# Latent attention: one query tile in each turn of the head loop, between the transposes and the values

## The chip, the cores and the metric

The kernel runs on one core of a Trainium2 chip. The metric is the device time of one execution in microseconds (us); the median of three runs of the kernel before is 1960.85 us. The engines are TensorE (PE, the matmuls, with PEld for its weight loads), VectorE (DVE), ScalarE (ACT), GpSimd (POOL) and SyncE (SP), which issues the weight loads. Matmuls write to PSUM, which has eight banks here.

## The reference

A model of three blocks over 512 positions of width 1024: a pooling and convolution mixer, an attention with latent keys and values, a third mixer, with a cross attention to a memory and a feed-forward part behind each of the first two. The change lies in the latent attention alone:

```python
def mla_attention(h, cos, sin, w_dq_dkv, q_norm_g, w_uq, kv_norm_g, w_ukv, w_o):
    c = h @ w_dq_dkv
    cq, ckv, k_pe = jnp.split(c, [Q_LORA, Q_LORA + KV_LORA], axis=-1)
    q = (rmsnorm(cq, q_norm_g) @ w_uq).reshape(b, t, MLA_HEADS, QK_NOPE + QK_ROPE)
    q_pe = apply_rope(q[..., QK_NOPE:], cos, sin)
    kv = (rmsnorm(ckv, kv_norm_g) @ w_ukv)          # k_nope and v of every head
    # per head: s = q . k * scale, causal mask, softmax, o = p @ v
    return o @ w_o
```

There are 16 heads; a head's query has 96 elements (64 and 32 rotated ones), its value 64; `q` comes from 384 latent elements.

## The kernel before

Each engine has its own program, in which the work stands in a written order; engines meet at semaphores, and an instruction that waits holds up everything behind it on its engine. All projections are done in three matmuls for each product, with weights and activations split into a high and a low part. Weights come in slabs: SP loads a slab into one of two raw buffers, ACT writes its high part (`w_hi`, two buffers), DVE the low part (`w_lo`, two buffers, line 1582, called by `split`), and PE uses both. The query projection has eight slabs of 576 columns, one for two heads; the slab behind them is the first of the output projection, with 2048 columns.

The latent attention works on the keys transposed (`lk`, named mla_k), the values (`lv`, mla_v) and a ring of four query buffers (`lq`, mla_q, head h in buffer h % 4). The head loop has 17 turns, h = 0 to 16; a turn is even or odd as its h is. In PE's program a turn holds:

- `scores(h)`: four blocks of 128 queries against 128, 256, 384 and 512 keys, with a small matmul behind each that adds the causal mask;
- in an even turn up to h = 12, `queries`: the two query tiles of heads h + 2 and h + 3, 18 matmuls (9 for a tile);
- `turn(h - 1)`: ten transposes of the softmax weights of the head before (line 1076), in four groups of 4, 3, 2 and 1;
- `values(h - 1)`: four products with the values, which are summed in bank 7.

The score blocks and the groups of transposes take three PSUM banks (4, 5, 6) in one fixed rotation (`LQ_SEQ`, `lq_place`): each waits until the one three places before it has been read. So the third group of a turn's transposes waits for the exponential of the fourth score block of the same turn (`lexp_done`), and the fourth for DVE's copy of the first group (`lt_done`). Query tiles go to banks 0 to 3.

DVE's program in a turn: the four maxima of `scores(h)` (line 1971), the reciprocal of the sums (line 1975), in an even turn the low half of the next slab (`split`), then in an even turn the query tile of head h + 2 (line 1958 scales it out of PSUM, line 1962 shuffles the rotated part for POOL), the four copies of the transposed weights (line 1985, into the single buffer `lpT`, mla_pT), in every second turn the low part of two finished heads (`h_lo`), and in an odd turn the query tile of head h + 2. ACT does the four exponentials, in an even turn the high half of the slab, then scales the weights by the reciprocals. POOL rotates the 32 elements of each query (lines 746 to 748).

Behind the head loop come the output projection (`mla_o`) and the second cross attention.

Of the kernel before, what the change touches and what calls it, by code (L numbers as in the profile page):

```python
# [32 lines left out]
MH = 16  # L33
NOPE, ROPE, VD = 64, 32, 64
QL, KVL = 384, 256
QKD = NOPE + ROPE
# [62 lines left out]
TILE0 = {}  # L99
# [30 lines left out]
SPLIT0 = {}  # L130
# [6 lines left out]
def build(nc, ins, out):  # L137
# [9 lines left out]
    with ctx:  # L147
# [12 lines left out]
        def sb(name, shape, dt=f32):  # L160
            here = top[0]
            top[0] += size(shape)
            return at(name, shape, here, dt)

        x = sb("x", [P, DT, T])
        h_hi = sb("h_hi", [P, DT, T], f32r)
        h_lo = sb("h_lo", [P, DT, T], f32r)
# [79 lines left out]
        cq_hi = put("cq_hi", [P, 3, T], f32r)  # L247
        cq_lo = put("cq_lo", [P, 3, T], f32r)
# [46 lines left out]
        bank = [ctx.enter_context(nc.psum_tensor(f"bank{i}", [P, T], f32)) for i in range(8)]  # L295
        stat = bank[7]

        def sem(name):
            return ctx.enter_context(nc.semaphore(name))
# [31 lines left out]
        split_lo = sem("split_lo")  # L331
# [73 lines left out]
        lo_hi = sem("lo_hi")  # L405
        lo_lo = sem("lo_lo")
# [69 lines left out]
        def free_before(stage, tile):  # L476

            return TILE0[stage] + tile - 3
# [291 lines left out]
        def _(pe):  # L770
            def mm(o, w, v, start, stop, **kw):
                return nc.tensor.matmul(o, w, v, start=start, stop=stop, **kw)  # L772

            def slab_tile(stage, n, tile, o, nk, weights, operand, ready=None, first=True, last=True, k0=0, inc=1,
                          inc_sem=None, shift=0, free=True):

                if free:
                    value = free_before(stage, tile) + shift
                    if not isinstance(shift, int) or value > 0:
                        pe.wait_ge(tile_free, value)
                for k in range(nk):
                    if ready is not None:
                        pe.wait_ge(ready[0], ready[1] + ready[2] * max(k + 1 - ready[3], 0) if len(ready) > 2
                                   else ready[1] + k + 1)
                    wh, wl = weights(k)
                    vh, vl = operand(k0 + k)  # L790
                    mm(o, wh, vh, first and k == 0, False)
                    mm(o, wh, vl, False, False)
                    m = mm(o, wl, vh, False, last and k == nk - 1)
                m.then_inc(inc_sem or slab_half, inc)
# [214 lines left out]
            for s, tiles in enumerate(([(0, 0, P), (1, P, P)], [(2, 0, P), (3, 64, 96)], [(4, 0, P), (5, P, P)])):  # L1009
                slab("dq", FIRST["dq"] + s, tiles, DT, 160 if s == 1 else 256, h_operand,  # L1010
                     ready=(split_lo, SPLIT0["mix1"]) if s == 0 else None)
                if s == 0:
                    stat_sum("mix1")
            for s in range(2):
                if s:
                    stat_sum("cq")
                n = FIRST["ukv"] + s
                pe.wait_ge(lo_done, splits_before(n) + 1)
                wh, wl = view(w_hi[n % 2], 2, 1024), view(w_lo[n % 2], 2, 1024)
                for i in range(12):  # L1020
                    tile = 12 * s + i
                    ready = (split_lo, SPLIT0["ckv"]) if tile == 0 else None
# [17 lines left out]
                                  lambda k: (ckv_hi[:, k, t * P:(t + 1) * P], ckv_lo[:, k, t * P:(t + 1) * P]),  # L1040
                                  lambda k: (vh[:, k], vl[:, k]), **last)

            def queries(pair):
                n = FIRST["uq"] + pair
                pe.wait_ge(lo_done, splits_before(n) + 1)
                wh, wl = view(w_hi[n % 2], 3, 192), view(w_lo[n % 2], 3, 192)
                for j in range(2):
                    slab_tile("uq", n, 2 * pair + j, bank[(TILE0["uq"] + 2 * pair + j) % 4][0:QKD, :], 3,
                              lambda k: (wh[:, k, j * QKD:(j + 1) * QKD], wl[:, k, j * QKD:(j + 1) * QKD]),
                              lambda k: (cq_hi[:, k, :], cq_lo[:, k, :]),  # L1050
                              ready=(split_lo, SPLIT0["cq"]) if pair + j == 0 else None)

            def lq_place(kind, h, j):
                r = LQ_AT[(kind, h, j)]
# [14 lines left out]
            def turn(h):  # L1069
                for j in range(NB):  # L1070
                    o = lq_place("T", h, j)
                    for i in range(j, NB):
                        if j == 0:
                            pe.wait_ge(lp_ready, 4 * h + i + 1)
                        c0 = QOFF[i] + j * P
                        m = nc.tensor.transpose(o[:, (i - j) * P:(i - j + 1) * P], lp[:, h % 2, c0:c0 + P], ident[:, :])  # L1076
                    m.then_inc(lt_ready, 1)

            def values(h):
                if h % 2 == 0:  # L1080
                    wait(pe, lo_lo, h // 2)
                r0 = (h % 2) * VD
                for j in range(NB):
                    pe.wait_ge(lt_done, 4 * h + j + 1)
                    m = mm(stat[r0:r0 + VD, j * P:], lv[:, j, h * VD:(h + 1) * VD], lpT[:, KOFF[j]:KOFF[j] + (NB - j) * P],
                           j == 0, j == NB - 1, skip_group_check=True)
                m.then_inc(lo_ready, 1)

            queries(0)
            pe.wait_ge(tile_free, TILE0["uq"])  # L1090
            pe.wait_ge(rope_ready, 1)
            for h in range(MH + 1):
                if h < MH:
                    scores(h)
                    if h % 2 == 0 and h // 2 + 1 < MH // 2:
                        queries(h // 2 + 1)
                if h:
                    turn(h - 1)
                    values(h - 1)
            linear("mla_o", (lo_lo, 0))  # L1100
            cross(1)
# [99 lines left out]
            for h in range(SWH + 2):  # L1201
# [10 lines left out]
                if h >= 2:  # L1212
                    e = h - 2
# [9 lines left out]
                if 1 <= h <= SWH:  # L1223
                    e = h - 1
# [11 lines left out]
            for s in range(4):  # L1236

                slab("w_out", FIRST["w_out"] + s, [(2 * s, 0, P), (2 * s + 1, P, P)], DT, 256, h_operand,
                     ready=(wo_lo, 2, 2, NB + 1) if s == 0 else None)
# [330 lines left out]
        def _(dve):  # L1570
# [10 lines left out]
            def low(lo_, v, hi):  # L1581
                return tt(lo_, v, hi.bitcast(f32), SUB)  # L1582
# [86 lines left out]
            for s in range(6):  # L1669
                n = FIRST["pc_in"] + s  # L1670
# [80 lines left out]
            def add_to_x(stage):  # L1751

                for s in range(4):
                    n = FIRST[stage] + s
                    split(n + 1)
                    for j in range(2):
                        i = 2 * s + j
                        dve.wait_ge(slab_half, 2 * n + 1 + j)
                        tt(x[:, i, :], x[:, i, :], bank[(TILE0[stage] + i) % 4][:, :], ADD).then_inc(tile_free, 1)  # L1759
# [137 lines left out]
            for s in range(3):  # L1897
                n = FIRST["dq"] + s
# [31 lines left out]
            for s in range(2):  # L1930
                n = FIRST["ukv"] + s
# [23 lines left out]
            def queries(h):  # L1955
                dve.wait_ge(slab_half, 2 * FIRST["uq"] + h + 1)
                wait(dve, ls_ready, 4 * (h - 3))
                stt(lq[0:QKD, h % 4, :], bank[(TILE0["uq"] + h) % 4][0:QKD, :], MLA_SCALE, rstd[0:QKD, :], MUL, MUL)\
                    .then_inc(tile_free, 1)
                dve.wait_ge(tile_free, TILE0["uq"] + h + 1)  # L1960
                wait(dve, q_ready, h - 1)
                nc.vector.stream_shuffle(lsh[h % 2][rr, :], lq[rr, h % 4, :], swap).then_inc(q_base, 1)
# [3 lines left out]
            for h in range(MH + 1):  # L1966
                e = h - 1
                if h < MH:
                    for i in range(NB):
                        dve.wait_ge(ls_ready, 4 * h + i + 1)  # L1970
                        nc.vector.tensor_reduce(nmax[:, h % 2, i:i + 1], bank[4 + LQ_AT[("S", h, i)] % 3][:, 0:(i + 1) * P],  # L1971
                                                AX.X, MAX, negate=True).then_inc(lmax_done, 1)
                    dve.wait_ge(lexp_done, 4 * h + 4)
                    wait(dve, lp_ready, 4 * (h - 1))
                    nc.vector.reciprocal(rinv[:, h % 2, :], rsum[:, h % 2, :]).then_inc(rinv_ready, 1)
                    if h % 2 == 0 and h // 2 + 2 <= MH // 2:
                        split(FIRST["uq"] + h // 2 + 2)
                    if h % 2 == 0 and h + 2 < MH:
                        queries(h + 2)
                if h:  # L1980
                    for j in range(NB):
                        dve.wait_ge(lt_ready, 4 * e + j + 1)
                        wait(dve, lo_ready, e)
                        n = (NB - j) * P
                        cp(lpT[:, KOFF[j]:KOFF[j] + n], bank[4 + LQ_AT[("T", e, j)] % 3][:, 0:n]).then_inc(lt_done, 1)  # L1985
                    if e % 2:
                        dve.wait_ge(lo_hi, e // 2 + 1)
                        low(h_lo[:, e // 2, :], stat[:, :], h_hi[:, e // 2, :]).then_inc(lo_lo, 1)
                if h % 2 and h + 2 < MH:
                    queries(h + 2)  # L1990
            add_to_x("mla_o")
            cross(1)
            dve.wait_ge(stat2_done, 2)
# [46 lines left out]
            n = FIRST["w_in"]  # L2040
# [52 lines left out]
            for h in range(SWH + 2):  # L2093
# [13 lines left out]
                if h >= 2:  # L2107
                    e = h - 2
# [8 lines left out]
                if 1 <= h <= SWH:  # L2117
                    e = h - 1
                    flat = wpT[:, :, :].rearrange("p a n -> p (a n)")
                    for b in range(2):  # L2120
                        dve.wait_ge(wt_ready, 2 * e + b + 1)
                        wait(dve, wo_ready, e)
                        n = 4 * P - b * P
# [6 lines left out]
                if h >= 2:  # L2130
                    e = h - 2
# [4 lines left out]
            for s in range(4):  # L2136
                n = FIRST["w_out"] + s
# [54 lines left out]
```

## Time and profile before

| | us |
|---|---|
| three runs: lowest, median, highest | 1959.42, 1960.85, 1965.22 |
| profiled execution | 1967.84 |
| its span | 1965.8 |
| PE busy | 1829.0 (93%) |
| DVE busy | 1088.9 (55%) |
| ACT busy | 668.7 (34%) |
| POOL busy | 214.9 (11%) |

The head loop of the latent attention begins at 882.13 us and the output projection at 1039.42 us of the span. In the timeline a row is one or several instructions of an engine that follow each other; the bracket gives the idle time of the engine before it and what released it. Matmuls overlap, so the duration of one in the row is longer than the distance to the next.

### The profile page before, as it was taken

To read this page: it belongs to the slowest core of one execution; us is meant where nothing else is said; L and a number is where in the kernel's file an instruction comes from. 1 tells how busy PE (TensorE), PEld (TensorE's weight loads), DVE (VectorE), ACT (ScalarE), POOL (GpSimd) and SP (SyncE) were. 2 spreads that over 40 slices of the span, in tenths; PEclk is the share of its full clock that TensorE was granted. 3 is DMA by queue.
4 is the path that set the end of the run, shared out by engine and by line. 5 is a ranking of instruction groups with operands and counts; after the bars stand their busy time and mean duration, and the time that the engine had idled before them with its cause. 6 is when DMAs were issued, how large, how long until landed. Compare 5 with 4: busy or idle time off the path is not lost.

```text
span 1965.8 us, 22201 instructions
## 1 busy us (share of the span) xinstructions
PE 1829.0 (93%) x8470; PEld 1423.1 (72%) x8470; DVE 1088.9 (55%) x1412; ACT 668.7 (34%) x988; POOL 214.9 (11%) x196
## 2 busy tenths in 40 slices
PE   5988899999999999889989999999999997999888
PEld 3785378677888888655547796778888885977667
DVE  6599754455555422765654554556555437354584
ACT  4221232333333212235542334243333112154462
POOL 1322030120000021124333000300000000000000
PEclk8999999999999999999999999999999998999989
DMA  5234522112332332100012250223233222312001
GB/s 160 86 114 145 192 86 86 43 65 86 107 103 89 102 96 83 62 18 19 28 43 79 93 166 28 86 85 101 92 106 100 83 95 65 107 49 65 22 1 64
DMA packets 156406, 162.11 MB, mean 82 GB/s; under 512 B 2902, under 2 KB 153871, under 8 KB 156335
## 3 DMA queue, kind: packets, MB, share of 16 engines
q1 hardware_dynamic: 155775, 160.44, 25.3%
q8 instruction: 48, 0.79, 0.2%
q0 software_dynamic: 240, 0.53, 0.2%
q14 instruction: 23, 0.19, 0.0%
q10 hardware_dynamic: 320, 0.16, 0.0%
HBM read 158.76 MB, written 2.10 MB: 82 GB/s over the span
## 4 chain that ended last, share of the span: by engine, by line
PE 81%; DVE 10%; issue 4%; ACT 2%; DMA 2%; POOL 1%; DVEq 0%; POOLq 0%; ACTq 0%
PE bank L772 80%; DMA w_raw<-in_w_ada_dram 1%; DVE cv L1665 1%; DVE w_lo L1582 1%; DVE h_lo L1608 1%; DVE rstd L1600 1%; ACT h_hi L1261 1%; DVE mla_pT L1985 1%; ACT sw_p L1261 0%; ACT mla_p L1261 0%; DVE nmax L1971 0%; PE bank L1076 0%; ACT w_hi L1261 0%; DVE nmax L2104 0%; DVE sw_p L2101 0%
## 5 line engine op out<-in xcount | busy, mean ns | idle before, releaser
L772 PE MATMUL bank<-h_hi,w_hi 128*128 128x512 f32 (+1 forms) x1464 | 586.2, 400 | 46.1 <-DVE h_lo L1582 14.7
L772 PE MATMUL bank<-h_hi,w_lo 128*128 128x512 f32 (+1 forms) x1464 | 575.5, 393 | 0.0
L772 PE MATMUL bank<-h_lo,w_hi 128*128 128x512 f32 (+1 forms) x1464 | 575.4, 393 | 0.0
L1582 DVE TENSOR_TENSOR w_lo<-w_raw,w_hi 128x2048 fp32r<-128x2048 f32 (+2 forms) x144 | 327.3, 2273 | 272.3 <-ACT w_hi L1261 271.9
L1261 ACT ACTIVATE w_hi<-w_raw 128x2048 fp32r<-128x2048 f32 (+2 forms) x144 | 260.9, 1812 | 502.2 <-PE bank L772 493.6
L772 PEld LDWEIGHTS bank<-h_hi,w_hi 128*128 128x128 f32 (+1 forms) x1464 | 277.9, 190 | 127.4 <-issue 41.1
L772 PEld LDWEIGHTS bank<-h_lo,w_hi 128*128 128x128 f32 (+1 forms) x1464 | 278.6, 190 | 58.7 <-issue 2.9
L772 PEld LDWEIGHTS bank<-h_hi,w_lo 128*128 128x128 f32 (+1 forms) x1464 | 277.8, 190 | 59.5
L772 PE MATMUL bank<-g_hi,w_hi 128*128 128x512 f32 x352 | 136.9, 389 | 0.0
L772 PE MATMUL bank<-g_lo,w_hi 128*128 128x512 f32 x352 | 136.9, 389 | 0.0
L772 PE MATMUL bank<-g_hi,w_lo 128*128 128x512 f32 x352 | 136.9, 389 | 0.0
L1261 ACT ACTIVATE fb<-sq,prm 128x512 f32<-128x512 f32 x44 | 35.7, 816 | 165.7 <-DVE sq L1817 165.7
L1665 DVE SCALAR_TENSOR_TENSOR cv<-glu,prm,cv 128x512 f32<-128x512 f32 x120 | 87.4, 801 | 0.0
L1817 DVE TENSOR_TENSOR sq<-bank,rstd 128x512 f32<-128x512 f32 x44 | 30.1, 688 | 95.0 <-PE bank L772 94.7
L772 PEld LDWEIGHTS bank<-g_lo,w_hi 128*128 128x128 f32 x352 | 66.1, 188 | 13.8
L772 PEld LDWEIGHTS bank<-g_hi,w_hi 128*128 128x128 f32 x352 | 66.1, 188 | 13.7
L772 PEld LDWEIGHTS bank<-g_hi,w_lo 128*128 128x128 f32 x352 | 66.1, 188 | 13.7
L709 POOL TENSOR_TENSOR sq<-x 128x512 f32<-128x512 f32 x5 | 5.2, 1042 | 605.3 <-DVE x L1759 330.2
L1759 DVE TENSOR_TENSOR x<-x,bank 128x512 f32<-128x512 f32 x32 | 22.0, 688 | 76.8 <-PE bank L772 76.2
L1261 ACT ACTIVATE g_hi<-fb 128x512 f32 (+1 forms) x44 | 27.8, 632 | 103.5 <-DVE fb L1832 103.5
L711 POOL TENSOR_TENSOR sq<-x 128x512 f32<-128x512 f32 x35 | 39.0, 1114 | 160.5 <-DVE x L1759 88.4
L712 POOL TENSOR_TENSOR sq<-sq,sq 128x512 f32<-128x512 f32 x37 | 55.5, 1500 | 2.9
(318 smaller groups left out, 2458.5 us busy)
## 6 DMA issues: line engine op xcount, KB each, us to landing
w_raw<-in_ffn_w_up_dram SPq DMA_DIRECT2D x44, 1024.0 KB, 5.0
w_raw<-in_xa_wkv_dram SPq DMA_DIRECT2D x16, 1024.0 KB, 5.4
w_raw<-in_ffn_w_down_dram SPq DMA_DIRECT2D x16, 1024.0 KB, 5.1
w_raw<-in_w_in_dram SPq DMA_DIRECT2D x13, 1024.0 KB, 5.3
w_raw<-in_w_ada_dram SPq DMA_DIRECT2D x12, 1024.0 KB, 5.1
w_raw<-in_xa_wq_dram SPq DMA_DIRECT2D x8, 1024.0 KB, 5.1
w_raw<-in_xa_wo_dram SPq DMA_DIRECT2D x8, 1024.0 KB, 5.2
w_raw<-in_pc_w_in_dram SPq DMA_DIRECT2D x6, 1024.0 KB, 5.0
```

The costliest lines, as they stand in the source:

```text
L709: link(nc.gpsimd.tensor_tensor(acc, src(i), src(i), MUL))
L711: link(nc.gpsimd.tensor_tensor(tmp, src(i), src(i), MUL))
L712: m = nc.gpsimd.tensor_tensor(acc, acc, tmp, ADD)
L772: return nc.tensor.matmul(o, w, v, start=start, stop=stop, **kw)
L1261: return nc.scalar.activation(o, i, f, **kw)
L1582: return tt(lo_, v, hi.bitcast(f32), SUB)
L1600: link(nc.vector.reciprocal(r, r))
L1608: stt(lo_[:, i, :], src(i), param(g, o + i), hi[:, i, :].bitcast(f32), MUL, SUB).then_inc(split_lo, 1)
L1665: m = stt(o, src, w, o, MUL, ADD)
L1759: tt(x[:, i, :], x[:, i, :], bank[(TILE0[stage] + i) % 4][:, :], ADD).then_inc(tile_free, 1)
L1817: tt(sq[j][:, :], bank[(tile + j) % 4][:, :], rstd[:, :], MUL).then_inc(tile_free, 1)
L1985: cp(lpT[:, KOFF[j]:KOFF[j] + n], bank[4 + LQ_AT[("T", e, j)] % 3][:, 0:n]).then_inc(lt_done, 1)
```

## The change

The query tiles are no longer made in pairs. PE makes the tiles of heads 0 and 1 ahead of the loop as before, and in each turn h up to 13 the one tile of head h + 2, behind the transposes of head h - 1 and ahead of the values of head h - 1. DVE takes the tile of head h + 2 out of PSUM in every turn behind the copies of the transposed weights, in even turns too, and the low part of two finished heads follows behind it. ACT, POOL and SP keep their order.

```diff
--- before.py
+++ after.py
@@ -1040,15 +1040,15 @@
                                   lambda k: (ckv_hi[:, k, t * P:(t + 1) * P], ckv_lo[:, k, t * P:(t + 1) * P]),
                                   lambda k: (vh[:, k], vl[:, k]), **last)
 
-            def queries(pair):
+            def queries(h):
+                pair, j = h // 2, h % 2
                 n = FIRST["uq"] + pair
                 pe.wait_ge(lo_done, splits_before(n) + 1)
                 wh, wl = view(w_hi[n % 2], 3, 192), view(w_lo[n % 2], 3, 192)
-                for j in range(2):
-                    slab_tile("uq", n, 2 * pair + j, bank[(TILE0["uq"] + 2 * pair + j) % 4][0:QKD, :], 3,
-                              lambda k: (wh[:, k, j * QKD:(j + 1) * QKD], wl[:, k, j * QKD:(j + 1) * QKD]),
-                              lambda k: (cq_hi[:, k, :], cq_lo[:, k, :]),
-                              ready=(split_lo, SPLIT0["cq"]) if pair + j == 0 else None)
+                slab_tile("uq", n, h, bank[(TILE0["uq"] + h) % 4][0:QKD, :], 3,
+                          lambda k: (wh[:, k, j * QKD:(j + 1) * QKD], wl[:, k, j * QKD:(j + 1) * QKD]),
+                          lambda k: (cq_hi[:, k, :], cq_lo[:, k, :]),
+                          ready=(split_lo, SPLIT0["cq"]) if h == 0 else None)
 
             def lq_place(kind, h, j):
                 r = LQ_AT[(kind, h, j)]
@@ -1087,15 +1087,17 @@
                 m.then_inc(lo_ready, 1)
 
             queries(0)
+            queries(1)
             pe.wait_ge(tile_free, TILE0["uq"])
             pe.wait_ge(rope_ready, 1)
             for h in range(MH + 1):
                 if h < MH:
                     scores(h)
-                    if h % 2 == 0 and h // 2 + 1 < MH // 2:
-                        queries(h // 2 + 1)
                 if h:
                     turn(h - 1)
+                if h + 2 < MH:
+                    queries(h + 2)
+                if h:
                     values(h - 1)
             linear("mla_o", (lo_lo, 0))
             cross(1)
@@ -1975,19 +1977,17 @@
                     nc.vector.reciprocal(rinv[:, h % 2, :], rsum[:, h % 2, :]).then_inc(rinv_ready, 1)
                     if h % 2 == 0 and h // 2 + 2 <= MH // 2:
                         split(FIRST["uq"] + h // 2 + 2)
-                    if h % 2 == 0 and h + 2 < MH:
-                        queries(h + 2)
                 if h:
                     for j in range(NB):
                         dve.wait_ge(lt_ready, 4 * e + j + 1)
                         wait(dve, lo_ready, e)
                         n = (NB - j) * P
                         cp(lpT[:, KOFF[j]:KOFF[j] + n], bank[4 + LQ_AT[("T", e, j)] % 3][:, 0:n]).then_inc(lt_done, 1)
-                    if e % 2:
-                        dve.wait_ge(lo_hi, e // 2 + 1)
-                        low(h_lo[:, e // 2, :], stat[:, :], h_hi[:, e // 2, :]).then_inc(lo_lo, 1)
-                if h % 2 and h + 2 < MH:
+                if h + 2 < MH:
                     queries(h + 2)
+                if h and e % 2:
+                    dve.wait_ge(lo_hi, e // 2 + 1)
+                    low(h_lo[:, e // 2, :], stat[:, :], h_hi[:, e // 2, :]).then_inc(lo_lo, 1)
             add_to_x("mla_o")
             cross(1)
             dve.wait_ge(stat2_done, 2)
```

The first place is PE in an even turn. `mla_k,mla_q` are scores, `later_b` the mask, `cq_..` a query tile, `ident,mla_p` the transposes, `mla_pT,mla_v` the values; w_hi_55 is one of the two buffers of high weights. Before:

```order
L772 MATMUL bank<-mla_k,mla_q 128x512 [waits lexp_done]
L772 MATMUL bank<-later_b,ident_b 128x128
L772 MATMUL bank<-cq_hi,w_hi_55 96x512 [waits tile_free,lo_done]
...
L772 MATMUL bank<-cq_hi,w_hi_55 96x512 [waits tile_free]
...
L1076 MATMUL bank<-ident,mla_p 128x128 [waits lp_ready,lexp_done]
L1076 MATMUL bank<-ident,mla_p 128x128 [waits lp_ready] x3
L1076 MATMUL bank<-ident,mla_p 128x128 [waits lexp_done]
L1076 MATMUL bank<-ident,mla_p 128x128 x2
L1076 MATMUL bank<-ident,mla_p 128x128 [waits lexp_done]
L1076 MATMUL bank<-ident,mla_p 128x128
L1076 MATMUL bank<-ident,mla_p 128x128 [waits lt_done]
L772 MATMUL bank<-mla_pT,mla_v 64x512 [waits lt_done]
```

The same place on PE now:

```order
L772 MATMUL bank<-mla_k,mla_q 128x512 [waits lexp_done]
L772 MATMUL bank<-later_b,ident_b 128x128
L1076 MATMUL bank<-ident,mla_p 128x128 [waits lp_ready,lexp_done]
L1076 MATMUL bank<-ident,mla_p 128x128 [waits lp_ready] x3
L1076 MATMUL bank<-ident,mla_p 128x128 [waits lexp_done]
L1076 MATMUL bank<-ident,mla_p 128x128 x2
L1076 MATMUL bank<-ident,mla_p 128x128 [waits lexp_done]
L1076 MATMUL bank<-ident,mla_p 128x128
L1076 MATMUL bank<-ident,mla_p 128x128 [waits lt_done]
L772 MATMUL bank<-cq_hi,w_hi_54 96x512 [waits tile_free,lo_done]
...
L772 MATMUL bank<-mla_pT,mla_v 64x512 [waits lt_done]
```

The two query tiles of 18 matmuls that stood between the scores and the transposes are gone from there; one of them stands between the transposes and the values, the other in the next turn at the same place.

The second place is DVE in an even turn, from the reciprocal of the softmax sums; `w_lo` is the low half of the slab, `mla_q` and `sq` are the query tile, `mla_pT` the copies. Before:

```order
L1975 RECIPROCAL rinv<-rsum 128x4 [waits lp_ready,lexp_done]
L1582 TENSOR_TENSOR w_lo_57<-w_raw_53,w_hi_55 128x576 [waits hi_done]
L1958 SCALAR_TENSOR_TENSOR mla_q<-bank,rstd 96x512 [waits ls_ready,slab_half]
L1962 STREAM_SHUFFLE sq_61<-mla_q 32x512 [waits q_ready,tile_free]
L1985 COPY mla_pT<-bank 128x512 [waits lo_ready,lt_ready]
L1985 COPY mla_pT<-bank 128x384 [waits lo_ready,lt_ready]
L1985 COPY mla_pT<-bank 128x256 [waits lo_ready,lt_ready]
L1985 COPY mla_pT<-bank 128x128 [waits lo_ready,lt_ready]
L1582 TENSOR_TENSOR h_lo<-bank,h_hi 128x512 [waits lo_hi]
```

The same place on DVE now (its line numbers are two higher):

```order
L1977 RECIPROCAL rinv<-rsum 128x4 [waits lp_ready,lexp_done]
L1584 TENSOR_TENSOR w_lo_57<-w_raw_53,w_hi_55 128x576 [waits hi_done]
L1985 COPY mla_pT<-bank 128x512 [waits lo_ready,lt_ready]
L1985 COPY mla_pT<-bank 128x384 [waits lo_ready,lt_ready]
L1985 COPY mla_pT<-bank 128x256 [waits lo_ready,lt_ready]
L1985 COPY mla_pT<-bank 128x128 [waits lo_ready,lt_ready]
L1960 SCALAR_TENSOR_TENSOR mla_q<-bank,rstd 96x512 [waits ls_ready,slab_half]
L1964 STREAM_SHUFFLE sq_61<-mla_q 32x512 [waits q_ready,tile_free]
L1584 TENSOR_TENSOR h_lo<-bank,h_hi 128x512 [waits lo_hi]
```

The query tile moved behind the four copies; the low half of the slab stays ahead of them.

## Rows read from the trace of the kernel before

**Rows 1.** The page's chain of waits: share of the span by engine.

```profile
PE 81%; DVE 10%; issue 4%; ACT 2%; DMA 2%; POOL 1%; DVEq 0%; POOLq 0%; ACTq 0%
```

**Rows 2.** Timeline of PE, turns 6 and 7: start us, duration us, engine, line.

```profile
938.08 0.49 PE L772 MATMUL bank<-mla_k,mla_q 96*128 96x128 f32 x2
...
940.72 0.46 PE L772 MATMUL bank<-cq_hi,w_hi 128*96 128x512 f32 x1
...
944.93 1.14 PE L1076 MATMUL bank<-ident,mla_p 128*128 128x128 f32 x9
...
948.87 0.49 PE L772 MATMUL bank<-mla_k,mla_q 96*128 96x128 f32 x2
...
952.07 0.93 PE L1076 MATMUL bank<-ident,mla_p 128*128 128x128 f32 x7
953.82 0.44 PE L1076 MATMUL bank<-ident,mla_p 128*128 128x128 f32 x2 [0.83 <-ACT mla_p L1261]
954.63 0.33 PE L1076 MATMUL bank<-ident,mla_p 128*128 128x128 f32 x1 [0.37 <-DVE mla_pT L1985]
954.89 2.37 PE L772 MATMUL bank<-mla_pT,mla_v 128*64 128x512 f32 x8
957.18 0.49 PE L772 MATMUL bank<-mla_k,mla_q 96*128 96x128 f32 x2
```

**Rows 3.** Timeline of DVE in turns 6 and 7.

```profile
940.94 0.69 DVE L1971 TENSOR_REDUCE nmax<-bank 128x1 f32<-128x512 f32 x1 [0.41 <-PE bank L772]
...
943.05 0.76 DVE L1582 TENSOR_TENSOR w_lo<-w_raw,w_hi 128x576 fp32r<-128x576 f32 x1 [0.40 <-ACT w_hi L1261]
943.73 0.68 DVE L1958 SCALAR_TENSOR_TENSOR mla_q<-bank,rstd 96x512 f32<-96x512 f32 x1
...
952.26 0.69 DVE L1971 TENSOR_REDUCE nmax<-bank 128x1 f32<-128x512 f32 x1 [0.95 <-PE bank L772]
...
953.90 1.67 DVE L1985 COPY mla_pT<-bank 128x512 f32<-128x512 f32 x4
```

**Rows 4.** Timeline of PE: first row of turns 14 and 15.

```profile
1019.33 0.49 PE L772 MATMUL bank<-mla_k,mla_q 96*128 96x128 f32 x2
...
1027.11 0.49 PE L772 MATMUL bank<-mla_k,mla_q 96*128 96x128 f32 x2
```

**Rows 5.** Timeline of PE and DVE in turn 12.

```profile
995.38 0.49 PE L772 MATMUL bank<-mla_k,mla_q 96*128 96x128 f32 x2
...
1006.03 0.48 PE L1076 MATMUL bank<-ident,mla_p 128*128 128x128 f32 x1 [2.65 <-DVE mla_pT L1985]
1006.44 4.53 PE L772 MATMUL bank<-mla_pT,mla_v 128*64 128x512 f32 x8
...
1001.58 2.29 DVE L1582 TENSOR_TENSOR w_lo<-w_raw,w_hi 128x2048 fp32r<-128x2048 f32 x1 [1.62 <-ACT w_hi L1261]
```

**Rows 6.** Timeline of PE: second query tile of turn 0, first row of turn 2.

```profile
890.15 0.40 PE L772 MATMUL bank<-cq_hi,w_hi 128*96 128x512 f32 x1
...
899.89 0.49 PE L772 MATMUL bank<-mla_k,mla_q 96*128 96x128 f32 x2
```

**Rows 7.** One wait of PE, and stretches by engine; PEclk: granted clock.

```profile
288.49 0.47 PE L772 MATMUL bank<-h_hi,w_hi 128*128 128x512 f32 x1 [1.69 <-DVE h_lo L1608]
...
core 0: us, PE busy (x) PEld busy (x) DVE busy (x) ACT busy (x) POOL busy (x), PEclk, DMA share, GB/s
289.00:292.00 3.00, 1.86 (x7) 0.90 (x6) 3.00 (x3) 3.00 (x6) 1.86 (x2) 1.00 0.00 0
419.00:422.00 3.00, 2.61 (x6) 2.12 (x7) 3.00 (x6) 2.98 (x4) 0.00 (x0) 0.50 0.00 0
791.00:794.00 3.00, 2.50 (x6) 2.04 (x7) 3.00 (x5) 0.00 (x0) 0.00 (x0) 0.50 0.00 0
1259.00:1262.00 3.00, 1.84 (x7) 0.97 (x6) 3.00 (x4) 3.00 (x6) 1.66 (x2) 1.00 0.00 0
899.89:995.38 95.49, 86.72 (x391) 50.81 (x390) 57.16 (x130) 48.22 (x130) 37.91 (x31) 1.00 0.10 32
1006.00:1010.00 4.00, 3.97 (x7) 1.49 (x8) 0.97 (x3) 0.00 (x0) 3.11 (x3) 0.50 0.60 208
```

## The prediction

> **What bounds the kernel now.** I read the chain of waits first, then the timeline of the matmul engine (PE) through the sixteen heads of the latent attention, and beside it the timeline of VectorE (DVE). The chain stands on PE for 81% of the span [rows 1], so a microsecond of PE time saved or lost in this stage moves the end; behind the stage the output projection keeps PE without a pause, so nothing there gives it back.
>
> In the head loop one turn h is: scores(h), the transposes of head h-1, values(h-1). In an even turn of the kernel before, two query tiles stand between scores and transposes; an odd turn has none. Turn 6 runs from 938.08 to 948.87, 10.79 us, turn 7 from 948.87 to 957.18, 8.31 us [rows 2]; together 19.10 us. Two query tiles take 940.72 to 944.93, 4.21 us, so 2.10 each; values take 954.89 to 957.18, 2.29 us.
>
> The point to see is what the transposes wait for. Scores and transposes share three PSUM banks in a fixed rotation, so the eighth and ninth transposes (call them T2) need the bank of the fourth score block, free only after DVE has taken its maximum and ScalarE (ACT) its exponential. The tenth (T3) needs DVE to have copied the first transposed block (T0's) out. In turn 7 PE shows both: seven transposes at 952.07 (0.93 us), then 0.83 us idle released by ACT, T2 at 953.82, then 0.37 us idle released by DVE, T3 at 954.63 [rows 2]. DVE started the last maximum at 952.26 and the copy at 953.90 [rows 3]: T2 comes 1.56 us behind the start of that maximum, T3 0.73 us behind the start of the copy, values 0.26 us behind T3. In turn 6 neither wait hurts, since 4.21 us of query matmuls lie over them.
>
> **The change part by part.** The same 16 query tiles are computed by the same instructions; each moves to between the transposes and the values of its turn, and the second of a pair moves one turn later. Matmuls, loads and POOL's work are the same in number and size, so only waiting can change.
>
> *Odd turns.* Up to T3 nothing differs: the scores are followed at once by the transposes, as in turn 7. Then comes one query tile. So an odd turn takes 8.31 + 2.10 = 10.41 us. The tile lies over the copies on DVE, but values did not wait for those before (they start 0.26 us behind T3), so this cover hides nothing that cost time.
>
> *Even turns.* Here the cover over the exponential and the copy goes. Counted from the start of scores: the last maximum starts at 2.86 (940.94 - 938.08) [rows 3], T2 at 2.86 + 1.56 = 4.42. T3 waits longer than in an odd turn, because DVE has a weight split between its reciprocal and the copies: the split starts at 943.05 (it waits for ACT's half of it) and the next instruction at 943.73, which is 2.79 us behind the maximum where the copy of turn 7 stands 1.64 us behind it [rows 3]. Before, the two query tiles covered this split; now the copies queue behind it and T3 waits for them. T3 comes at 2.86 + 2.79 + 0.73 = 6.38, then 0.26, a query tile of 2.10 and values of 2.29: 11.03 us. Turn 14 of the kernel before, an even turn that has neither query tile nor split, gives the same by another way: 7.78 us [rows 4], plus 2.10, plus the 2.79 - 1.64 = 1.15 of the split, is 11.03.
>
> A pair is then 10.41 + 11.03 = 21.44 instead of 19.10: **2.34 us more**. There are five such pairs (turns 2 to 11): 11.7 us. Bounds: if the split did not hold T3, 1.19 a pair; if T2 did not wait either, nothing.
>
> *Turns 12 and 13.* Turn 12 splits the first slab of the output projection, 2.29 us on DVE from 1001.58 [rows 5]. Before, T3 waited for it at 1006.03, and DVE's query work stood ahead of the copy besides. In the new order that work follows the copies, and T3 comes at about 1001.58 + 2.29 + 0.73 = 1004.60 by the clock of that turn, 9.22 behind the start at 995.38. With 0.26 + 2.10 + 2.29 that is 13.87 for turn 12, and 10.41 for turn 13: 24.28, against 23.95 measured from 995.38 to 1019.33 [rows 4, 5]. But the 23.95 contain a loss of clock: behind the wait the granted clock is 0.50 (1.2 instead of 2.4 GHz) and the row of the values reads 4.53 instead of 2.37 us [rows 2, 5, 7]. Without it the two turns would take 10.65 + 0.26 + 2.29 + 8.31 = 21.51, so **one such fall costs 2.44 us** here. PE's pause in turn 12 grows from 2.65 to over 4 us, so I keep the fall: 24.28 + 2.44 - 23.95 = 2.8 us more (0.3 if the clock stayed up).
>
> *Turn 1.* It starts one tile earlier, at 890.15, and takes what an odd turn takes, 10.41: it ends at 900.56 against 899.89 [rows 6], 0.7 us more (between 0 and 1.5, as DVE evacuates the query tile just as the scores arrive). Turns 14 to 16 have no tile in either order.
>
> *The clock in the even turns.* PE idles about 0.85 us before T2 and 1.52 us before T3 there, 2.4 us within 2.8. The odd turns before have 0.83 + 0.37 = 1.2 us at their transposes, and from turn 2 to turn 11 the granted clock is 1.00 [rows 7]. The trace has a like stretch four times, at the start of four stages: a wait of 1.69 us and smaller ones close behind it. Behind two of them the granted clock was 0.50, behind the other two 1.00 [rows 7]. So I count a fall in every second of the five even turns, at the 2.44 of turn 12: 5 x 1/2 x 2.44 = 6.1 us (none: 0; all five: 12.2; at most 4.4 each, if tile and values both ran at half clock).
>
> The odd turns speak on how often: they pause for 1.2 us at their transposes, turn after turn, and the clock holds. The Trainium skill, "TensorE: Matmul & The Clock Gate", section "A second HAM failure mode: psum-queue depth-cycling", says that a matmul engine that pauses briefly between groups as it cycles through PSUM banks can swing between half and full clock in every round. By that page every even turn would fall (12.2 us in place of 6.1), and the odd turns would have fallen already, which this trace denies; it is the second rival below.
>
> *Sum.* 0.7 + 11.7 + 2.8 + 6.1 = 21.3 us. The profiled execution took 1967.84 (span 1965.8), so its like would take about 1989; against the median of the runs, 1960.85, that is 1982.
>
> **The rivals.**
> 1. The clock holds in the even turns, or falls once: 15.2 to 17.6 us, about 1977. For it: the odd turns and two of the four like stretches. Against it: PE's pauses are longer than in the odd turns.
> 2. The clock falls in four or five of them: 25 to 27.5 us, about 1987; up to 1998 at the dearest price. For it: ten transposes are all that PE does for some 4 us. Against it: the two like stretches that stayed at full clock.
> 3. The split doesn't hold the copies (ACT and DVE get to it sooner in the new order): five pairs at 1.19, in sum 9.5 us and few falls, about 1971 to 1976. Against it: ACT's exponential stands ahead of the split and must end first.
> 4. Faster: what the odd turns wait for is hidden by the query tile now behind the transposes. If the 0.83 + 0.37 us of an odd turn were really the values waiting for the copies, seven odd turns would give 8.4 us back, and with the even turns unharmed the time would be about 1952. It decides where PE stands when ACT releases it: for it speaks only that DVE's copy is named at T3; against it that both waits sit on transposes, which in the new order come ahead of the query tile.
> 5. No change to be told (within 0.3%, 5.9 us, about what a measurement of this kernel can tell): the waits at T2 and T3 in the even turns would have to be as small as in turn 6, though nothing covers them any more.
>
> **How the numbers follow.** Forecast (two or three falls) 0.45; rival 1 0.22; rival 2 0.23; rival 3 0.04; rival 4 0.03; rival 5 0.03. Slower is the sum of the first four, 0.94; same 0.03; faster 0.03. The predicted time is 1982. The range goes from 1972 (rival 3, few falls) to 1993 (all five falls, somewhat dearer than in turn 12); it leaves out rivals 4 and 5 and the dearest falls.
>
> **What would show it.** In the profile after: pairs of turns 21.4 us apart where the clock holds; in an even turn PE idle about 0.85 us before T2 by ACT and 1.5 us before T3 by DVE's copy; the copy directly behind the split on DVE; values never waiting; a pause of over 4 us in turn 12 with half clock behind it; some even turns at 0.50 granted clock and about 2.4 us longer. Wrong is the sum if pairs stay near 19.1, if T3 doesn't wait for the split, or if the stages behind the head loop give time back.

## The result: slower by 1.0%, and the profile after

The changed kernel takes 1982.74 us (median of 6 runs, 1979.24 to 1989.59) against 1963.91 us (6 runs, 1959.42 to 1967.96) for the kernel before: ratio 1.010, interval 1.0075 to 1.0126. Timed once more on another occasion, it took 1989.07 against 1963.83 us: 1.0137, interval 1.0109 to 1.0165. The forecast was 1982.

The profiled execution after has a span of 1977.8 us, 12.0 more than before, but spans are a poor measure here: the head loop began at 882.13 in the profile before and at 875.00 in this one, for reasons ahead of the loop (see the runs e8 and e9). The loop itself went from 157.29 to 175.81 us, 18.5 more. The chain of waits stands on PE as before [rows 1]. This is the page's line of it, share of the span by engine:

```profile
PE 80%; DVE 10%; issue 4%; ACT 3%; DMA 2%; POOL 1%; DVEq 0%; POOLq 0%; ACTq 0%
```

PE lost a point and ACT, which it waits for, gained one; a loss of 1% in one stage hardly shows in shares of the span. The timeline of PE in turn 8 of the changed kernel answers to turn 6 in [rows 2]:

```profile
959.56 0.49 PE L772 MATMUL bank<-mla_k,mla_q 96*128 96x128 f32 x2
...
962.22 1.09 PE L1076 MATMUL bank<-ident,mla_p 128*128 128x128 f32 x7
963.98 0.44 PE L1076 MATMUL bank<-ident,mla_p 128*128 128x128 f32 x2 [0.67 <-ACT mla_p L1263]
965.94 0.33 PE L1076 MATMUL bank<-ident,mla_p 128*128 128x128 f32 x1 [1.53 <-DVE mla_pT L1985]
966.04 0.46 PE L772 MATMUL bank<-cq_hi,w_hi 128*96 128x512 f32 x1
...
968.28 2.37 PE L772 MATMUL bank<-mla_pT,mla_v 128*64 128x512 f32 x8
970.58 0.49 PE L772 MATMUL bank<-mla_k,mla_q 96*128 96x128 f32 x2
...
975.53 0.44 PE L1076 MATMUL bank<-ident,mla_p 128*128 128x128 f32 x2 [0.82 <-ACT mla_p L1263]
976.34 0.33 PE L1076 MATMUL bank<-ident,mla_p 128*128 128x128 f32 x1 [0.37 <-DVE mla_pT L1985]
976.44 0.46 PE L772 MATMUL bank<-cq_hi,w_hi 128*96 128x512 f32 x1
```

Both waits are there: 0.67 us for ACT ahead of the eighth transpose (T2), 1.53 us for DVE ahead of the tenth (T3). Behind them come the query tile and the values without a pause. The last three rows are from turn 9, an odd one: its two waits are those of turn 7 in [rows 2], and the query tile comes behind them. DVE in turn 8, to be set beside [rows 3]:

```profile
962.42 0.69 DVE L1973 TENSOR_REDUCE nmax<-bank 128x1 f32<-128x512 f32 x1 [0.41 <-PE bank L772]
963.96 0.18 DVE L1977 RECIPROCAL rinv<-rsum 128x4 f32<-128x4 f32 x1 [0.84 <-ACT mla_p L1263]
964.53 0.76 DVE L1584 TENSOR_TENSOR w_lo<-w_raw,w_hi 128x576 fp32r<-128x576 f32 x1 [0.39 <-ACT w_hi L1263]
965.21 1.68 DVE L1985 COPY mla_pT<-bank 128x512 f32<-128x512 f32 x4
968.39 0.69 DVE L1960 SCALAR_TENSOR_TENSOR mla_q<-bank,rstd 96x512 f32<-96x512 f32 x1 [1.51 <-PE bank L772]
```

The copies begin 2.79 us behind the last maximum, directly behind the split, and T3 0.73 us behind that, just as it was worked out. Turn 6 is one of two even turns where the clock fell, and turn 12 has the long split. PE in both, and the granted clock (PEclk, the third value from the end) of stretches of the loop:

```profile
936.61 0.49 PE L772 MATMUL bank<-mla_k,mla_q 96*128 96x128 f32 x2
...
942.99 0.33 PE L1076 MATMUL bank<-ident,mla_p 128*128 128x128 f32 x1 [1.53 <-DVE mla_pT L1985]
946.66 2.57 PE L772 MATMUL bank<-mla_pT,mla_v 128*64 128x512 f32 x8
949.16 0.49 PE L772 MATMUL bank<-mla_k,mla_q 96*128 96x128 f32 x2
...
1013.07 0.48 PE L1076 MATMUL bank<-ident,mla_p 128*128 128x128 f32 x1 [4.29 <-DVE mla_pT L1985]
1017.32 3.08 PE L772 MATMUL bank<-mla_pT,mla_v 128*64 128x512 f32 x8
```

```profile
944.00:947.00 3.00, 3.00 (x8) 1.65 (x7) 0.23 (x1) 0.00 (x0) 0.00 (x0) 0.50 0.20 66
893.78:936.61 42.83, 35.42 (x157) 19.74 (x157) 22.99 (x52) 19.29 (x52) 15.11 (x13) 1.00 0.06 15
1013.00:1018.00 5.00, 4.93 (x11) 2.79 (x12) 1.58 (x5) 0.00 (x0) 0.00 (x0) 0.50 0.63 210
```

In turn 6 the clock is at half behind the pause, the query tile takes the loss and the values are nearly back at their 2.37 us; the turn takes 12.55 instead of 11.02. In turn 12 PE pauses 4.29 us, against 2.65 in [rows 5].

The lengths of the turns, from the first score matmul of one to that of the next (us):

| turns | before | after |
|---|---|---|
| 0 and 1 | 17.76 | 18.78 |
| even / odd, full clock | 10.79 / 8.31 | 11.02 / 10.40 |
| even turns at half clock behind the pause | none | 6 and 10, 12.55 each |
| 12 and 13 | 15.52 + 8.43 | 16.40 + 10.40 |
| 14 | 7.78 | 7.77 |
| loop | 157.29 | 175.81 |

### The profile page after: what moved, and what is told of

The parts are those of the page before. It is cut to its first block, busy times and chain, and to the rows that moved or that the text cites. A ratio compares the mean times of both kernels' runs of the same rounds, so it can differ in the third digit from the quotient of the medians.

```text
span 1977.8 us, 22209 instructions
## 1 busy us (share of the span) xinstructions
PE 1825.1 (92%) x8470; PEld 1416.5 (72%) x8470; DVE 1088.5 (55%) x1412; ACT 668.1 (34%) x988; POOL 214.6 (11%) x196
## 4 chain that ended last, share of the span: by engine, by line
PE 80%; DVE 10%; issue 4%; ACT 3%; DMA 2%; POOL 1%; DVEq 0%; POOLq 0%; ACTq 0%
PE bank L772 79%; DMA w_raw<-in_w_ada_dram 1%; DVE cv L1667 1%; DVE w_lo L1584 1%; DVE h_lo L1610 1%; DVE rstd L1602 1%; ACT sw_p L1263 1%; ACT h_hi L1263 1%; DVE nmax L1973 1%; DVE mla_pT L1985 1%; ACT w_hi L1263 1%; ACT mla_p L1263 1%; DVE nmax L2104 0%; DVE sw_p L2101 0%; DVE h_lo L1584 0%
```

## The experiments

All loop and turn lengths are from one profile each. Ratios are to the kernel before on the same chip; they come from all runs of both kernels and need not equal the quotient of the two medians.

**The split behind the copies (e1).** The theory is that T3 waits because the copies queue behind DVE's split.

```diff
                     nc.vector.reciprocal(rinv[:, h % 2, :], rsum[:, h % 2, :]).then_inc(rinv_ready, 1)
-                    if h % 2 == 0 and h // 2 + 2 <= MH // 2:
-                        split(FIRST["uq"] + h // 2 + 2)
...
                         cp(lpT[:, KOFF[j]:KOFF[j] + n], ...).then_inc(lt_done, 1)
+                if h < MH and h % 2 == 0 and h // 2 + 2 <= MH // 2:
+                    split(FIRST["uq"] + h // 2 + 2)
                 if h + 2 < MH:
                     queries(h + 2)
```

> The changed kernel with DVE's weight split moved behind the four copies. Theory (T3 waits because the copies queue behind the split): the wait before T3 in even turns falls from 1.53 to 0.37 us, an even turn from 11.0 to about 9.9; turn 12 from 16.4 to about 10; no half clock any more in even turns. Head loop about 160.5 us against 157.3 before and 175.8 after, so the time is 2 to 5 us above the kernel before (within 0.3%). Rival (T3 waits for the exponential or the transposes themselves, the split is not in the way): even turns stay at 11.0 and the time at 1% above before.

Measured: 1964.65 us, ratio 1.0015 (0.9998 to 1.0032), no difference to before. Loop 160.35 us; even turns 9.86, turn 12 9.85, odd turns 10.40. PE at T2 and T3 in turn 8:

```profile
959.21 0.44 PE L1076 MATMUL bank<-ident,mla_p 128*128 128x128 f32 x2 [0.67 <-ACT mla_p L1263]
960.02 0.33 PE L1076 MATMUL bank<-ident,mla_p 128*128 128x128 f32 x1 [0.37 <-DVE mla_pT L1983]
```

T3's wait falls from 1.53 to 0.37 us; T2's stays, since nothing covers ACT's exponential. One instruction moved on DVE takes back 15.5 of the 18.5 us (5 x 1.16 in the even turns, 6.55 in turn 12, 3.1 for two falls that don't come): the split ahead of the copies was the dearest part of the new order, in turn 12 above all (16.40 to 9.85).

**Spare matmuls in the pauses (e4).** It separates the waiting from the clock. Each spare matmul repeats the first product of the query tile that follows, which overwrites it.

```diff
+            def fill(h, count):
...
+                for i in range(count):
+                    mm(bank[(TILE0["uq"] + h) % 4][0:QKD, :], wh[:, 0, ...], cq_hi[:, 0, :], True, True)
...
-            def turn(h):
+            def turn(h, first=0, second=0):
                 for j in range(NB):
+                    if j == 2 and first:
+                        fill(h + 3, first)
+                    if j == 3 and second:
+                        fill(h + 3, second)
...
-                    turn(h - 1)
+                    even = h % 2 == 0 and h + 2 < MH
+                    turn(h - 1, 2 if even else 0, (18 if h == 12 else 5) if even else 0)
```

> The changed kernel with spare matmuls in the pauses of the even turns 2 to 12: 2 ahead of T2, 5 ahead of T3 (18 in turn 12), each the first product of the query tile that follows, written to that tile's bank and overwritten by it. Theory (pauses cost twice: as waiting, and by the clock that falls behind them): the granted clock stays 1.00 from turn 2 to 13, every pair takes 21.4 us, turns 12 and 13 about 24.3 instead of 26.8; head loop about 170 us instead of 175.8; time about 12 to 14 us above before. Rival (the clock falls for another reason than the pauses, or costs nothing because PE waits anyway): turn 12 stays at 16.4 us and the time at 19 us above before.

Measured: 1977.23 us, ratio 1.0073 (1.005 to 1.0096); loop 170.16 us; even turns 11.03 at most, turn 12 13.78, odd turns 10.40. The stretch from turn 2 to turn 13:

```profile
894.00:1028.00 134.00, 121.73 (x538) 68.84 (x536) 71.50 (x159) 60.15 (x160) 47.99 (x39) 1.00 0.10 31
```

The granted clock is 1.00 throughout. Work that is thrown away makes the kernel faster, by 5.6 us in the loop: 3.1 in turns 6 and 10 (2 x 1.53) and 2.6 in turn 12 (16.40 - 13.78). The totals bear it out: the four executions of e4 took 1974.60 to 1979.73 us, the four of the changed kernel on the same chip 1981.23 to 1993.34. The remaining 12.9 us of the loop over before are no loss of clock: they are waits and the tile in turn 1, less the fall that the kernel before has in its own turn 12.

**DVE's new order alone (e6).** PE's program from before, DVE's from after.

> PE's order of the kernel before with DVE's new order (copies ahead of the query tile in even turns). Theory (the loss is PE's order alone; DVE's new order is harmless and even brings T3 of turn 12 forward by 1.4 us): pairs stay at 19.1 us, turn 12 goes from 15.5 to 14.1 or, if the clock then holds, 11.7 us; time 1 to 4 us below before. Rival (the query tile that leaves PSUM later on DVE delays the rotation on POOL or the next maxima): pairs above 19.3 us and the time above before.

Measured: 1963.13 us, ratio 0.999 (0.9976 to 1.0004). Pairs stay at 19.10; turn 12 is 11.70, with the clock up. PE there, against 1006.03 in [rows 5]:

```profile
997.73 0.33 PE L1076 MATMUL bank<-ident,mla_p 128*128 128x128 f32 x1 [1.15 <-DVE mla_pT L1983]
997.99 2.37 PE L772 MATMUL bank<-mla_pT,mla_v 128*64 128x512 f32 x8
```

So DVE's new order alone costs nothing; the loss comes with PE's. DVE's part shortens the pause of turn 12 from 2.65 to 1.15 us, and the granted clock behind it is 1.00 where it was 0.50; the loop gains 3.9 us, too little to tell in the total. These 3.9 us are 1.50 of the shorter pause and 2.44 of the clock, the price that the prediction had worked out.

**The kernel before with the split behind the copies (e5).**

```diff
-                    if h % 2 == 0 and h // 2 + 2 <= MH // 2:
-                        split(FIRST["uq"] + h // 2 + 2)
                     if h % 2 == 0 and h + 2 < MH:
                         queries(h + 2)
...
+                if h < MH and h % 2 == 0 and h // 2 + 2 <= MH // 2:
+                    split(FIRST["uq"] + h // 2 + 2)
+                if h:
```

> The kernel before with DVE's split moved behind the copies, nothing else. Theory (in the even turns 2 to 10 the two query tiles cover the split, in turn 12 they don't): pairs stay at 19.1 us, turn 12 goes from 15.5 to about 10.8 us with the full clock; time 4 to 6 us below before. Rival (the wait of turn 12 is the first slab's load or ACT's half, not DVE's order): turn 12 stays above 14 us and the time as before.

Measured: 1960.15 us, ratio 0.9991 (0.998 to 1.0003). Pairs 19.10, as expected: the query tiles covered the split there. Turn 12 falls from 15.52 to 10.79, the full 4.7 us, and the loop to 152.40, 4.9 less. The total, expected 4 to 6 us lower, cannot be told from before: its interval ends 3.9 us below, and why it shows less than the loop is open.

**The tile ahead of the transposes (e2), and the late split with it (e3).** The same single tile in each turn, but where the cover is wanted.

```diff
                     scores(h)
+                if h + 2 < MH:
+                    queries(h + 2)
                 if h:
                     turn(h - 1)
-                if h + 2 < MH:
-                    queries(h + 2)
-                if h:
                     values(h - 1)
```

> One query tile in each turn, but between the scores and the transposes, DVE as in the changed kernel. Theory (a query tile saves time where it covers the exponential and the copy, that is ahead of the transposes): odd turns 9.2 us (8.31 + 2.10 - 1.2 of waits covered), even turns 8.9, a pair 18.1 against 19.1 before and 21.4 after; turn 12 still pauses ahead of T3, about 11.8 us at full clock; time 5 to 9 us below before. Rival (it is the spreading over both turns that costs, not the place): pairs near 21 us, time 15 us or more above before.

Measured: 1960.87 us, ratio 0.9994 (0.9979 to 1.0009); loop 151.91; odd turns 9.24, even 8.94, a pair 18.18; turn 12 14.01 with half clock, where 11.8 at full clock was expected. The pairs came out as expected; the total, expected 5 to 9 us lower, cannot be told from before: the loop gained 5.4 us, and the runs spread from 1954.62 to 1968.07. In the profile the gain is lost again behind the loop: from its end to the end of the span pass 931.5 us, against 926.4 before. The run e3 adds the edit of e1 to this one.

> As the run with the tile between scores and transposes, and DVE's split behind the copies besides. Theory (both covers together): odd turns 9.2 us, even turns 8.7, turn 12 no longer than another even turn and without a fall of the clock; head loop about 145 us against 157.3 before, time 10 to 13 us below before. Rival (the split behind the copies comes too late for the maxima of the next turn): even turns or the turns behind them lengthen again, time no lower than in the run without the late split.

Measured: 1954.98 us, ratio 0.9963 (0.9951 to 0.9975), faster, but by 6.8 us where 10 to 13 were expected; loop 148.21 instead of 145. PE in turn 8 of it:

```profile
958.01 0.45 PE L772 MATMUL bank<-cq_hi,w_hi 128*96 128x512 f32 x1
...
960.14 1.14 PE L1076 MATMUL bank<-ident,mla_p 128*128 128x128 f32 x9
961.52 0.33 PE L1076 MATMUL bank<-ident,mla_p 128*128 128x128 f32 x1 [0.24 <-DVE mla_pT L1982]
```

T2 doesn't wait at all (nine transposes in one row) and T3 0.24 us. Even turns are 8.70 and odd ones 9.24: the place costs or saves, not the spreading over both turns. The rival was right in one turn: turn 13 took 12.10 us, because the split of 2048 columns, now behind the copies of turn 12, held up the next maxima. PE and DVE there:

```profile
998.24 2.28 DVE L1583 TENSOR_TENSOR w_lo<-w_raw,w_hi 128x2048 fp32r<-128x2048 f32 x1
...
1002.54 1.08 DVE L1972 TENSOR_REDUCE nmax<-bank 128x1 f32<-128x128 f32 x3
```

```profile
1003.37 1.62 PE L772 MATMUL bank<-mla_k,mla_q 96*128 96x512 f32 x2 [1.57 <-ACT mla_p L1262]
```

**The first output slab still later (e7).** The edit is shown against e3.

```diff
-                if h < MH and h % 2 == 0 and h // 2 + 2 <= MH // 2:
+                if h < 12 and h % 2 == 0:
                     split(FIRST["uq"] + h // 2 + 2)
+                if h == 14:
+                    split(FIRST["uq"] + 8)
```

> As the run with the tile between scores and transposes and the split behind the copies, but DVE's split of the first output slab (2048 columns) done behind the copies of turn 14 instead of turn 12. Theory (that split delays the maxima of turn 13 by 2.85 us, and nothing needs the slab before turn 17): turn 13 falls from 12.1 to 9.2 us, head loop from 148.2 to about 145.4, the time another 3 us lower, 0.5% below before. Rival (the next slab's load or split then comes too late for the output projection): the gain comes back as a wait behind turn 16.

Measured: 1952.76 us against 1962.43, ratio 0.9951 (0.9937 to 0.9964), below both kernels. Turn 13 is 9.24, the loop 145.38; the output projection does not wait.

**Which even turns fall (e0, e8, e9).** The changed kernel again, three times; e8 and e9 are one execution each.

> The changed kernel once more, beside the others. Theory: two or three of the even turns 2 to 10 fall to half clock, which ones and how many changes from execution to execution; the even turns at full clock take 11.0, the odd ones 10.4 us; head loop 172 to 180 us, time 15 to 25 us above before. Rival (the falls are tied to certain turns): turns 6 and 10 again, and no other.

> The changed kernel, one look. Two profiles showed the clock fall in turns 6 and 10 and no other of the five even turns; executions differ by 10 us and more, and by the mean granted clock. Theory: in a slower execution with a lower mean clock more than two of the even turns 2 to 10 fall, each 1.5 to 2.4 us longer. Rival: always turns 6 and 10, and the slower executions lose their time outside the head loop.

> The same as the look before it: two falls in turns 6 and 10, or others, and where a slower execution loses its time.

Measured: in all of them turns 6 and 10 fell and no other of the five, 12.54 to 12.56 us each; the loop took 175.68, 175.69 and 175.81 us. My theory that the turns change from execution to execution is wrong. The slower execution, e9 (1987.34 us, span 1985.3), began its loop at 882.52, and its clock was at half at two stage starts ahead of it, where it held in the first profile after:

```profile
419.00:422.00 3.00, 2.33 (x6) 1.84 (x7) 3.00 (x5) 2.98 (x4) 0.06 (x1) 0.50 0.00 0
791.00:794.00 3.00, 2.48 (x6) 1.71 (x6) 3.00 (x5) 0.27 (x1) 0.30 (x1) 0.50 0.00 0
```

These are two of the four stretches of [rows 7]. The profile before was one of this kind too: against e9 its span is 19.5 us shorter (1985.3 - 1965.8), near the 18.5 of the loops.

**Moving the moment (e10, e11).** Five or ten spare matmuls ahead of the scores of turn 2, one execution each.

```diff
             for h in range(MH + 1):
+                if h == 2:
...
+                    for i in range(5):
+                        mm(bank[(TILE0["uq"] + 4) % 4][0:QKD, :], wh[:, 0, 0:QKD], cq_hi[:, 0, :], True, True)
                 if h < MH:
                     scores(h)
```

> The changed kernel with five spare matmuls ahead of the scores of turn 2 (about 1.15 us, written to the bank of the next query tile and overwritten by it), so that all later turns come 1.15 us later against the start of the loop. In four profiles the clock fell in turns 6 and 10 and no other of the five. Theory (all five pauses are alike, and the moment at which one comes decides whether the clock falls): other turns fall than 6 and 10, or another number of them. Rival (something in turns 6 and 10 differs, as their weight slabs or buffers): turns 6 and 10 again.

> The same with ten spare matmuls, about 2.3 us. Theory: again other turns fall than with five and than with none. Rival: turns 6 and 10 again.

Measured: 1989.13 and 1992.73 us, against 1960.95 for the kernel before. With five, turns 2, 6 and 10 fell (12.48, 12.59, 12.59 us), with ten turns 2, 4 and 8 (12.48, 12.59, 12.59). The others took 11.02. The shift, read from turn 1, was 1.2 and 2.4 us. The granted clock in turns 2, 4 and 8 of e11:

```profile
912.00:915.00 3.00, 3.00 (x9) 1.97 (x8) 0.69 (x3) 0.11 (x1) 0.00 (x0) 0.51 0.32 98
936.00:939.00 3.00, 3.00 (x7) 1.26 (x6) 0.87 (x3) 0.00 (x0) 0.00 (x0) 0.50 0.17 58
980.50:983.50 3.00, 3.00 (x7) 1.31 (x6) 0.94 (x3) 0.00 (x0) 0.00 (x0) 0.50 0.80 282
```

So nothing in turns 6 and 10 themselves makes them fall, and the moment at which a pause comes has a part in it. (The spare matmuls are added work as well as a shift; a shift by other means was not tried.) That moment seems to count from the start of the loop, since the same turns fell in loops that began between 875.00 and 882.52; what sets it stays open. The moment has a part in the price too. Turn 12 of e10 has the same pause as after, and its values are back at 2.37 us where they took 3.08:

```profile
1024.06 0.48 PE L1076 MATMUL bank<-ident,mla_p 128*128 128x128 f32 x1 [4.29 <-DVE mla_pT L1992]
...
1027.65 2.37 PE L772 MATMUL bank<-mla_pT,mla_v 128*64 128x512 f32 x8
```

Against the 13.78 us of e4, where the clock holds, the fall in turn 12 costs 2.6 us after, 2.4 in e11 (16.15) and 1.3 in e10 (15.04).

## Why the prediction was right, point by point

- *Odd turns* (10.41 forecast): 10.40. The query tile behind the transposes covers nothing; rival 4 is out, since the waits of 0.82 and 0.37 us stayed ahead of the tile.
- *Even turns* (11.03): 11.02, T2 by ACT and T3 by the copy behind the split. The pause before T3 is 1.52 as forecast (1.53), the one before T2 0.67 instead of 0.85, because I took the length of seven transposes from an odd turn. e1 showed the split's part, e3 that with the tile ahead of the transposes both waits nearly go. Rivals 3 and 5 are out. Five pairs: 5 x 2.32 = 11.6 us, forecast 11.7.
- *Turns 12 and 13* (2.8): 26.80 - 23.95 = 2.85. T3 came 9.14 us into the turn (forecast 9.22). e4 puts the clock's part at 2.6, where I had 2.44.
- *Turn 1* (0.7): 18.78 - 17.76 = 1.0 for turns 0 and 1. Turn 1 took 10.77 instead of 10.41, since its fourth score block waited 0.80 us for ACT, where that of turn 3 waits 0.32.
- *The clock in the even turns* (6.1): 3.1. This is the term that was mis-sized: two falls instead of the 2.5 counted, and above all 1.53 us for each instead of the 2.44 taken from turn 12. In turn 12 before, all the values ran at half clock (4.53 us in [rows 5]); in turn 6 after, the query tile did and the values were nearly back (2.57 us in the rows of the result). What was wrong in it is to carry the price of one pause over to another: e10 shows that even the same pause has two prices. Rivals 1 and 2, at most one fall and at least four, did not occur, but with a shift of the moment e10 and e11 gave three. The Trainium skill ("TensorE: Matmul & The Clock Gate", "A second HAM failure mode: psum-queue depth-cycling") tells of a kernel whose clock swings because TensorE pauses briefly between groups of matmuls as it cycles through PSUM banks. The prediction read that as a fall in every even turn, and no run here bears this out: at most three of the five fell, and the odd turns with 1.2 us of pauses never did.
- *Sum*: 1.0 + 11.6 + 2.85 + 3.1 = 18.5 us, forecast 21.3. That the median met the forecast within 1 us is luck in part: the median before rose from 1960.85 to 1963.91 with more runs, and this made up for the 2.8 us by which the sum was too large. The loop is the fairer measure. Rightly, nothing behind it gave time back: from its end to the end of the span pass 926.4 us before and 927.0 after.

## What to carry to other kernels

Independent work that is to cover a wait must stand ahead of the instruction that waits, in the program of the engine that waits; the row in the timeline whose bracket has the idle time tells which that is. Before such work is taken away from a place, list what else it covered there: here the weight split of another engine's queue, which then stood ahead of the copy that PE needs. Pauses close together cost a second time when the clock falls behind them (1.3 to 2.6 us a fall here), so taking them away can be worth more than their sum.

## What the runs showed of the hardware that was not expected

Which of several equal pauses brings the clock to half repeats from execution to execution (turns 6 and 10 in four profiles), and in one execution each a shift of 1.2 or 2.4 us ahead of them moved it to other turns. The price of a fall shifts in the same way: behind the same pause of 4.29 us in turn 12 it was 2.6, 2.4 and 1.3 us. What sets either stays open. Spare matmuls in the pauses, whose results are overwritten, saved 5.6 us in a loop of 176.
